# Value chunks 2 and 3 taken by turns in eight PSUM banks, with the high and low activations stored by pairs of row tiles

### What does this kernel compute?

```python
a = rmsnorm(h, norm_mix[i])
proj = a @ w_in[i]                                  # (512, 2048) @ (2048, 7168)
hq, hf, hi, hg, aq, ak, av = jnp.split(proj, split_idx, axis=-1)
y_hg = hgrn2_mixer(hq, hf, hi, hg, lb_all[i], hg_norm[i])       # values: hi
y_att = chunk_attention(aq, ak, av, rel_bias[i])                # values: av
h = h + jnp.concatenate([y_hg, y_att], axis=-1) @ w_out[i]
h = h + conv_ffn(rmsnorm(h, norm_ffn[i]), w_up[i], conv_w[i], conv_b[i], w_down[i])
gate = jax.nn.sigmoid(rmsnorm(h, norm_ple[i]) @ w_ple_gate[i])
h = h + gate * (p[i] @ w_ple_proj[i])
return rmsnorm(h, final_norm)
```

### What was edited?

Chunks V 2 and V 3 are no longer taken one after the other but by turns: V 2's half 0, then V 2's half k and V 3's half k - 1 up to the last, and V 3's last half. V 2 stays in banks 0 to 3 and V 3 goes to banks 4 to 7, so that the two sums stand beside each other; the attention's results move from banks 4 and 5 to banks 2 and 3. The second recurrence product is issued one half earlier (behind V 2's half 0), its sum of squares behind V 2's half 1, ahead of V 3's first half, whose banks wait until the history, the recurrence and its root have been read out of them. The first attention product comes one half earlier with respect to the end of V 2. `a_hi` and `a_lo` are stored as eight pairs of row tiles, high and low part of a pair side by side, each pair being one place of 8 KB per partition; a place comes free when V 3 has read that pair. The number of places, bytes and matmuls is the same.

```diff
--- before.py
+++ after.py
@@ -58,7 +58,7 @@
 EARLY_SQ = {4: 0, 6: 1, 8: 2, 10: 3, 12: 4}
 
 RING = 7
-QUARTERS = 8
+PAIRS = KT // 2
 UW = 2048
 HW = UW // 2
 NHIGH = 6
@@ -81,8 +81,13 @@
         OF.append((_kind, _h, _k))
         OF += [_own.pop(0) for _ in range(_follow[_k])]
 assert not _own
+OF += [("V", _c, _k) for _c in range(2) for _k in range(KT // 2)]
+
+OF += [("V", 2, 0)]
+for _k in range(1, KT // 2):
+    OF += [("V", 2, _k), ("V", 3, _k - 1)]
+OF += [("V", 3, KT // 2 - 1)]
 for _kind, _count, _halves in [
-        ("V", 4, 8),
         ("O", DC, KT // 2),
         ("U", 2 * UC, KT // 2),
         ("D", DC, FFT // 2),
@@ -126,8 +131,9 @@
 LEVEL_AT = [LAST["F", 3] + 2, LAST["F", 7] + 2]
 HIST_AT = [LEVEL_AT[0] + LEVELS + 1, LEVEL_AT[1] + LEVELS]
 LB_AT = LAST["K", 0] + 10
-REC_AT = [LAST["V", 0] + 2, LAST["V", 1] + 2]
-ATT_AT = [LAST["V", 2] + 2, LAST["V", 3] + 2]
+REC_AT = [LAST["V", 0] + 2, LAST["V", 1] + 1]
+ATT_AT = [LAST["V", 2] + 1, LAST["V", 3] + 2]
+assert FIRST["V", 3] == REC_AT[1] + 2
 
 H_SQUARED = [LAST["O", DC - 1] + 4, LAST["D", DC - 1] + 1]
 H_TURN = {}
@@ -139,9 +145,9 @@
 
-FIRST_FREE = [0] * RING + [FIRST["V", 3] + 2 * (_i // 2) + 2 for _i in range(QUARTERS)]
+FIRST_FREE = [0] * RING + [OF.index(("V", 3, _k)) + 1 for _k in range(PAIRS)]
 FIRST_FREE += [REC_AT[1] + 3] * 2 + [HIST_AT[1] + 2] * 3 + [LAST["V", 3] + 4]
-LAST_HELD = [HALVES] * (RING + QUARTERS) + [LAST["U", 0]] * 2 + [HALVES] * 2 + [LAST["U", 14], LAST["U", 2]]
+LAST_HELD = [HALVES] * (RING + PAIRS) + [LAST["U", 0]] * 2 + [HALVES] * 2 + [LAST["U", 14], LAST["U", 2]]
 PLACES = len(FIRST_FREE)
 
@@ -162,6 +168,17 @@
     return slot_of, load_of, before
 
+
+
+class Rows:
+
+
+    def __init__(self, pairs):
+        self.pairs = pairs
+
+    def __getitem__(self, at):
+        rows, kt, cols = at
+        return self.pairs[kt // 2][rows, kt % 2, cols]
 
 def level_offset(m):
@@ -339,12 +356,16 @@
 
         a_at = cursor[0]
-        a_hi = put("a_hi", [P, KT, S], F32R)
-        a_lo = put("a_lo", [P, KT, S], F32R)
+        hi_pairs, lo_pairs = [], []
+        for i in range(PAIRS):
+            pair_at = cursor[0]
+            hi_pairs.append(put(f"a_hi{i}", [P, 2, S], F32R))
+            lo_pairs.append(put(f"a_lo{i}", [P, 2, S], F32R))
+            pair_end, cursor[0] = cursor[0], pair_at
+            add_unit(f"ring{RING + i}")
+            assert cursor[0] == pair_end
+        a_hi, a_lo = Rows(hi_pairs), Rows(lo_pairs)
         a_end = cursor[0]
-        for i in range(QUARTERS):
-            cursor[0] = a_at + i % 2 * (a_end - a_at) // 2 + i // 2 * 4 * UW
-            add_unit(f"ring{RING + i}")
         for raw_unit, low_unit in spare:
             ring.append(raw_unit)
             low_ring.append(low_unit)
@@ -500,12 +521,12 @@
                     sp.wait_ge(half_done, 2 * before[u] + 2)
                 elif slot_of[u] == PLACES - 1:
                     sp.wait_ge(y_att, 2)
-                elif slot_of[u] >= RING + QUARTERS + 2:
+                elif slot_of[u] >= RING + PAIRS + 2:
                     sp.wait_ge(hist_done, 2)
-                elif slot_of[u] >= RING + QUARTERS:
+                elif slot_of[u] >= RING + PAIRS:
                     sp.wait_ge(y_ready, 2)
                 elif slot_of[u] >= RING:
-                    sp.wait_ge(half_done, FIRST["V", 3] + 2 * ((slot_of[u] - RING) // 2) + 2)
+                    sp.wait_ge(half_done, FIRST_FREE[slot_of[u]])
                 if u == HALVES // 2 - 1:
                     load_half(2 * u)
                     load_half(2 * u + 1)
@@ -619,7 +640,7 @@
                     act.wait_ge(mix_done, c)
                 for j in (0, 2):
                     act.wait_ge(iv_done, (ST - 1) * c + j + 1)
-                    nc.scalar.activation(iv[:, j, :], bank[j][:], ACT.Copy,
+                    nc.scalar.activation(iv[:, j, :], bank[j + (4 if c == 3 else 0)][:], ACT.Copy,
                                          scale=tok_rstd[:, j:j + 1]).then_inc(iv_act, 1)
 
             def copy_hist(g):
@@ -641,7 +662,7 @@
             def copy_att(c):
 
                 act.wait_ge(mix_done, 2 + c + 1)
-                src = bank[4 + c][:, 0:GH * T].rearrange("p (h t) -> p h t", t=T)
+                src = bank[2 + c][:, 0:GH * T].rearrange("p (h t) -> p h t", t=T)
                 dst = y[:, HEADS + GH * c:HEADS + GH * c + GH, :]
                 nc.scalar.activation(dst[:, :, 0:OWN], src[:, :, HALO:T], ACT.Copy)
                 nc.scalar.activation(dst[:, :, OWN:T], src[:, :, 0:HALO], ACT.Copy).then_inc(y_att, 1)
@@ -991,7 +1012,7 @@
                     dve.wait_ge(mix_done, c)
                 for j in (1, 3):
                     dve.wait_ge(*((iv_done, (ST - 1) * c + j + 1) if j < ST - 1 else (half_done, LAST["V", c] + 1)))
-                    nc.vector.tensor_scalar(iv[:, j, :], bank[j][:], tok_rstd[:, j:j + 1], None,
+                    nc.vector.tensor_scalar(iv[:, j, :], bank[j + (4 if c == 3 else 0)][:], tok_rstd[:, j:j + 1], None,
                                             ALU.mult).then_inc(iv_dve, 1)
 
             def gate_o(g):
@@ -1248,6 +1269,7 @@
 
             def window_values(n, c, k):
 
+                first = 4 if c == 3 else 0
                 for kk in range(2):
                     kt = 2 * k + kk
                     hi, lo = parts(n, kk, S)
@@ -1257,12 +1279,14 @@
                                 pe.wait_ge(tile_read, 2 * HEADS - 1 + j)
                             else:
                                 pe.wait_ge(own_copied, len(OWN_PARTS) - 3 + j)
-                        if kt == 0 and c:
+                        if kt == 0 and 0 < c < 3:
                             pe.wait_ge(iv_act if j % 2 == 0 else iv_dve, 2 * (c - 1) + j // 2 + 1)
+                        if kt == 0 and c == 3:
+                            pe.wait_ge(*((hist_copied, 4) if j < 2 else (hg_sq, 2) if j == 2 else (hg_root, 2)))
                         x_hi, x_lo = a_hi[:, kt, j * P:(j + 1) * P], a_lo[:, kt, j * P:(j + 1) * P]
-                        nc.tensor.matmul(bank[j][:], x_hi, hi, start=kt == 0, stop=False)
-                        nc.tensor.matmul(bank[j][:], x_lo, hi, start=False, stop=False)
-                        mm = nc.tensor.matmul(bank[j][:], x_hi, lo, start=False, stop=kt == KT - 1)
+                        nc.tensor.matmul(bank[first + j][:], x_hi, hi, start=kt == 0, stop=False)
+                        nc.tensor.matmul(bank[first + j][:], x_lo, hi, start=False, stop=False)
+                        mm = nc.tensor.matmul(bank[first + j][:], x_hi, lo, start=False, stop=kt == KT - 1)
                         if kt == KT - 1 and j < ST - 1:
                             mm.then_inc(iv_done, 1)
                 return mm
@@ -1320,7 +1344,7 @@
                     mm = own_columns(n, k, bank[2 + s % 2][0:T, :], a_hi, a_lo, S - T, S, KT)
                 elif kind == "O":
                     if k == 0:
-                        pe.wait_ge(iv_dve if i % 2 else iv_act, 6 + i // 2 + 1)
+                        pe.wait_ge(*((iv_act, 5) if i == 0 else (iv_dve, 5) if i == 1 else (y_att, i - 1)))
                     mm = own_columns(n, k, bank[i][0:T, :], y_hi, y_lo, 0, T, KT, (yl_ready, 0) if i == 0 else None)
                 elif kind == "U":
                     if k == 0:
@@ -1446,7 +1470,7 @@
                     pe.wait_ge(hist_copied, 4)
                 for i in range(GH):
                     for j in range(ST):
-                        mm = nc.tensor.matmul(bank[4 + c][:, i * T:(i + 1) * T], iv[:, j, i * P:(i + 1) * P],
+                        mm = nc.tensor.matmul(bank[2 + c][:, i * T:(i + 1) * T], iv[:, j, i * P:(i + 1) * P],
                                               prob_t[:, GH * c + i, j, :], start=j == 0, stop=j == ST - 1)
                 mm.then_inc(mix_done, 1)
 
```

### Where does the old version spend its time?

One profiled execution on the slowest core, in us unless ns is written; L12 is line 12 of the kernel. 1 busy time (PEld: TensorE's weight loads), 2 busy tenths in 40 slices (PEclk: granted clock), 3 DMA queues, 4 the chain that ended last, 5 costly groups with the idle time before them and its releaser, 6 DMA issues.

```text
span 973.2 us, 10854 instructions; the slowest of 8 cores (965.1 to 973.2 us)
## 1 busy us (share of the span) xinstructions
PE 917.8 (94%) x4102; PEld 629.2 (65%) x4102; DVE 673.3 (69%) x760; ACT 573.0 (59%) x747; POOL 93.4 (10%) x76
## 2 busy tenths in 40 slices
PE   6899999999999999999999999999999989987686
PEld 4776677778888888888855555555555554454342
DVE  5887556666654432322379889999988899997875
ACT  6754554655221222121367888888888887866675
POOL 0000000000000000000000033333333330000001
PEclk9999999999999999999999999999999999988899
DMA  8985557665222263256999999999999999999991
GB/s 268 317 263 174 176 170 212 194 200 169 71 69 81 87 200 103 87 174 191 276 324 336 341 336 342 337 340 335 332 335 337 334 332 337 338 337 335 339 323 51
DMA packets 35662, 241.00 MB, mean 248 GB/s; under 512 B 4502, under 2 KB 4886, under 8 KB 7446
## 3 DMA queue, kind: packets, MB, share of 16 engines
q1 hardware_dynamic: 34000, 237.26, 75.0%
q10 hardware_dynamic: 1610, 3.06, 1.3%
HBM read 239.77 MB, written 0.52 MB: 247 GB/s over the span
## 4 chain that ended last, share of the span: by engine, by line
PE 51%; DVE 24%; DMA 13%; ACT 7%; issue 3%; SPq 1%; ACTq 0%; DVEq 0%
DVE ring_lo L871 18%; DMA ring<-in_weights 11%; PE bank L1263 6%; PE bank L1265 6%; PE bank L1264 6%; PE bank L1228 5%; PE bank L1230 5%; PE bank L1229 5%; PE bank L1277 4%; PE bank L1279 4%; PE bank L1278 4%; ACT w_hi L564 3%; DVE spare_lo L871 3%; ACT tap L691 2%; DVE tap L1087 1%
## 5 line engine op out<-in xcount | busy, mean ns | idle before, releaser
L871 DVE TENSOR_TENSOR ring_lo<-ring,w_hi 128x1024 fp32r<-128x1024 f32 x380 | 465.1, 1260 | 183.5 <-ACT w_hi L564 182.2
L564 ACT ACTIVATE w_hi<-ring 128x1024 fp32r<-128x1024 f32 x380 | 384.7, 1056 | 234.1 <-PE bank L1265 107.7
L1277 PE MATMUL bank<-w_hi,n_hi 128*66 128x512 f32 x352 | 139.0, 395 | 0.5 <-DVE n_lo L1077 0.5
L1278 PE MATMUL bank<-w_hi,n_lo 128*66 128x512 f32 x352 | 138.3, 393 | 0.0
L1279 PE MATMUL bank<-ring_lo,n_hi 128*66 128x512 f32 x292 | 114.9, 393 | 0.0
L531 POOL TENSOR_TENSOR tap<-tap,tap 128x256 f32<-128x256 f32 x22 | 36.3, 1651 | 688.5 <-DVE tap L1087 688.5
L1263 PE MATMUL bank<-w_hi,a_hi 128*128 128x512 f32 x256 | 101.4, 396 | 0.0
L1264 PE MATMUL bank<-w_hi,a_lo 128*128 128x512 f32 x256 | 99.6, 389 | 0.0
L1228 PE MATMUL bank<-a_hi,w_hi 128*128 128x512 f32 x224 | 90.4, 404 | 1.3 <-DVE ring_lo L871 1.3
L1230 PE MATMUL bank<-a_hi,ring_lo 128*128 128x512 f32 x224 | 87.9, 393 | 0.0
L1229 PE MATMUL bank<-a_lo,w_hi 128*128 128x512 f32 x224 | 87.7, 392 | 0.0
(11 more groups left out here) (213 smaller groups left out, 1177.2 us busy)
## 6 DMA issues: line engine op xcount, KB each, us to landing
ring<-in_weights SPq DMA_DIRECT2D x191, 1024.0 KB, 17.9
spare<-in_weights SPq DMA_DIRECT2D x28, 1024.0 KB, 16.1
xs<-in_x SPq DMA_DIRECT2D x8, 512.0 KB, 12.1
ring<-in_weights SPq DMA_DIRECT2D x4, 512.0 KB, 20.4
bias<-in_bias ACTq DMA_DIRECT2D x1, 1056.0 KB
ring<-in_weights SPq DMA_DIRECT2D x4, 256.0 KB, 8.4
h<-in_x_own ACTq DMA_DIRECT2D x1, 528.0 KB
gain_row<-in_gain_rows ACTq DMA_DIRECT2D x1, 512.0 KB, 9.8
```

The lines of the kernel that those rows point to most:

```text
L564: nc.scalar.activation(high_part(n), raw(n), ACT.Copy).then_inc(hi_ready, 1)
L871: nc.vector.tensor_tensor(low_part(n), raw(n), high_part(n).bitcast(F32), ALU.subtract).then_inc(lo_ready, 1)
L1277: nc.tensor.matmul(out, x_hi[:, kt, t0:t1], hi, start=kt == 0, stop=False)
L1278: nc.tensor.matmul(out, x_lo[:, kt, t0:t1], hi, start=False, stop=False)
```

### What were the times without the change?

| | before |
|---|---|
| time, median of 3 runs (lowest to highest) | 969.91 us (967.92 to 971.07) |
| profiled execution: its own time | 974.97 us |
| its span, slowest core | 973.2 us |
| spans of the eight cores | 965.1 to 973.2 us |
| TensorE busy | 917.8 us, 94% |
| VectorE busy | 673.3 us, 69% |
| ScalarE busy | 573.0 us, 59% |
| DMA | 241.00 MB, mean 248 GB/s |

### What did the forecast say?

The prediction took the weight stream to bound the kernel from about 442 us. Five units owed at 485 us would become three, two units or about 6 us less, with other waits hidden: 965 us, range 959 to 970.

### Did it help?

About level: a run takes 0.34% less time than it did.

| | before | after |
|---|---|---|
| time, median of 20 runs each (lowest to highest) | 970.03 us (967.84 to 972.2) | 967.25 us (964.55 to 969.01) |
| ratio after / before, 95% interval | | 0.9966 (0.9959 to 0.9974) |
| profiled execution: its own time | 974.97 us | 964.55 us |
| ScalarE's waits for weights behind 800 us, core 5 | 22.0 us | 10.9 us |

By the ratio the change is worth 0.34%, some 3.3 us of 970; the two medians lie 2.8 us apart. The two profiled executions lie 10.4 us apart, since that of before was 5 us over its median and that of after 2.7 us under; so sizes are taken from the medians and the ratios, and the traces are used for where time goes. In the later measurements some executions fell in a slower state of the chip; the ratios leave them out and the medians do not, so where the two differ the ratio counts.

A forecast was written before the change was run, and what follows sets the result against it.

The forecast's parts named there:

- The stream sets the end: From about 442 us the weight stream bounds the kernel; bytes moved ahead of 560 to 840 us save 3.1 us a unit.
- The value stage has idle stream time, and the places were what it lacked: At 431 to 442 us the weight queue waits for places, share 0.31; freed singly, seven instead of six by 474 us.
- Its times for the second to fourth pair of places: Value stage, old order: the eight places come free two at a time, at about 442, 453, 463 and 474 us.
- The two units are kept to the end, 6 us: At 485 us some five units owed before, three after; the two units' difference shortens the end by about 6 us.
- TensorE's work stays the same: Whole change: TensorE does the same work, so no time is gained or lost by its amount.
- the eviction wait taken away and the root wait added: One at a chunk boundary, one behind the second recurrence's root: each under a microsecond, hidden behind the stream.
- The other side, a stall in the value stage: Mixed-in recurrence stalls TensorE, the stream idles around 474 us, giving about 974 us; slower was given 0.08.

### Why was the prediction right, and where its sum failed?

The main cause of the measured gain, as far as the runs show it: the places under the activations come free earlier, so the weight stream is further when the stages begin in which it runs without a pause. At 475 us it had moved 83.86 MB for 81.67 (means of the cores), at 560 us some 0.9 MB more than before, and TensorE's own time for the stage is unchanged (134.43 and 134.47 us). With the eight places freed at the old positions again, and the new order, banks and storage kept, the kernel took 967.66 us beside 967.69 of the kernel before (ratio 0.9999, 0.9988 to 1.001; 0.9988 in a first run); with the change whole the ratio is 0.9966 (0.9959 to 0.9974). These ratios come from different measurements, between which the kernel before went from 970.03 to 967.69 us, so what the old positions take back is argued from them and not shown side by side. That the change itself gains does show side by side in one other pair: with the same two loads cut from both kernels, before took 963.08 us and after 960.8.

- **The stream sets the end: right.** The forecast said that a load saved ahead of the long stretch at 336 GB/s is worth 3.1 us. Cutting two loads of 1 MB to a sixteenth in the kernel before, 1.9 units less, gave 4.9 us, 2.6 us a unit (1.9 to 3.4 by the interval); in that trace six of eight cores had no load left on their late chain, so this is rather a lower bound.
- **The value stage has idle stream time, and the places were what it lacked: right.** At 431 to 442 us the share of the queue went from 0.31 to 0.51, with 97 and 187 GB/s, and 2.19 MB more (mean of the cores) had moved by 475 us. The forecast of two units was about right for that moment. Its times for the second to fourth pair of places were about 4 us early (456.5, 467.4 and 478.3 us for 453, 463 and 474): it left out the first attention product, 3.7 us of TensorE, which before stands behind the first pair. The change moves this product behind the seventh place, which is a second way in which places come free earlier.
- **The two units are kept to the end, 6 us: this is the term that was mis-sized.** The forecast put the debt at 485 us, loads whose place is open and that have not landed, at five units in the old order and three in the new, and the lead at the difference. Counted from the traces (loads issued less bytes moved, means of the cores) it was about 2.9 and 2.1 units. The new order owed none at 475 us: every core stood at 83.86 MB with all open places full, and a queue with no place idles (share 0.65 from 474 to 485 us, where before it was 0.97). The old order owed loads and ran at full share, so it caught up 0.86 MB between 475 and 500 us. At 560 us the lead was 1.1 MB in these two traces. Taking in other runs that are the same up to there (one of before, three of after), the means are 109.8 and 110.7 MB: 0.9 MB, 0.86 of a unit, 2.7 us at 3.1 us a unit. Measured were 3.3 us (2.5 to 4.0). That the two agree so well is in part luck: the two traces of the kernel before lie 0.7 MB apart at 560 us. The forecast's remark that in the up-projection the queue waits for TensorE "but with loads outstanding" holds (share 1.00 from 560 to 840 us).
- **TensorE's work stays the same: right for its time.** From the first recurrence product to the output projection it takes 134.43 us before and 134.47 after; the eviction wait taken away and the root wait added leave no mark on it. The new order does act on the stream, by the attention product that it moves.
- **The other side, a stall in the value stage: did not happen.** TensorE is busy throughout the windows from 431 to 500 us.

What was not foreseen is how near the next limit lies. With two more units of loads cut the changed kernel fell to 960.8 us, with six to no less, 961.96 us. With six cut and VectorE relieved of eight splits it took 955.32 us. So the next limit is VectorE's splitting, and beyond at most two further units of lead no stream improvement can be seen until the splitting shrinks.

One thing stays open: how the gain divides between freeing the eight places singly and moving the attention product. With the old positions but the new order the stream was 0.5 MB ahead of before at 560 us (110.35 MB, mean of its two traces), and ScalarE's waits for these loads behind 800 us were as short as after the change (10.7 us, mean of the cores, where before had 18.9). That lead would be 1.5 us; its two ratios, 0.9988 and 0.9999, show about 0.6 us. Traces of one kernel differ by about as much, so the share of the moved product is not settled; a run of the two kernels side by side would be needed.

### What carries over to other kernels?

Look for the stage in which the load queue idles for want of buffers while a later stage is bound by it; there, the order of the work that frees buffers is a lever, even if no engine's work changes. Size it by the bytes ahead at the point where the queue first runs without pause, not at the moment when the places come free: a queue that is owed nothing stops, and the slower version catches up meanwhile. Then cut a few loads outright, before and after: this prices a buffer, and shows which limit comes next and how near. When a part of a change is put back, check in the trace that the times went back with it, not only the positions in the program, and time it beside the whole change, since the kernel before moved by 2 us from one measurement to the next here.

### What did the runs show of the hardware?

With all eight cores streaming, each moved 336 to 339 GB/s between 560 and 800 us, in both kernels. The Trainium skill, "HBM Reference", section Specifications (TRN2), gives some 358 GB/s a core when both cores of a pair stream; by that figure a unit is an estimated 2.9 us. The traces lie 5 to 6% below it, and their number was used.

In the value stage of the kernel before, a share of 0.96 of the engines moved 273 GB/s (463 to 474 us), and 1.00 moved 336 later (560 to 840 us). A queue busy by its share was here not one at its best rate; no run separates the reason.

A split of 128 x 1024 floats takes 1.22 us (median of the 380 on the ring in the changed kernel's trace). In rows without a pause they start closer together: 17 in 19.30 us and 16 in 18.16 are 1.14 us each. The Trainium skill, "VectorE: DVE Perf Modes", section "The TRN2 errata", gives (N + 151) / 0.96 ns for a float32 tensor by tensor addition; for the subtraction here, with N = 1024, that is an estimate of 1.22 us. The single operation agrees; back to back the trace has less.
